# Laying the rows of each weight load in memory in another order

### What is the reference?

```python
h = rms_norm(x, norm_mix_pre)
qa, ka, va, qx, pin, gl = split(h @ w_in)            # 1024 x 5376
oa = window_attention(qa, ka, va, rel_bias, sinks)
mk, mv = split(rms_norm(mem, norm_mem) @ w_mem_kv)   # 1024 x 1024
ox = memory_attention(qx, mk, mv)
op = multiscale_pool(pin, w_map, scale)
merged = gates[0] * (oa @ w_a) + gates[1] * (ox @ w_x) + gates[2] * (op @ w_p)
x = x + rms_norm(merged @ w_out, norm_mix_post)
h = rms_norm(x, norm_ffn_pre)
f = (silu(h @ w_gate) * (h @ w_up)) @ w_down         # d_ff 2816
x = x + rms_norm(f, norm_ffn_post)
```

### Which lines change?

The host stores the rows of each load's block in another order, and the load reads them back in that order, so each partition gets the same data as before. Write the partition as 8a+b, with a from 0 to 15 and b from 0 to 7: before, it came from row 8a+b of the block, and now it comes from row 16b+a. The last three pieces, which come in parts, are left as they were.

```diff
@@ load_run @@
-                rows = weights[P * first:P * (first + n), :].rearrange("(p n) c -> p (n c)", n=n)
+
+                rows = weights[P * first:P * (first + n), :].rearrange("(b a n) c -> a b (n c)", a=16, n=n)
                 sp.dma_start(slots[:, at:at + n, :].rearrange("p n c -> p (n c)"), rows).then_inc(slot_in[at], 16)
@@ weight_pieces @@
-    runs = [np.stack(out[first:first + n], axis=1).reshape(P * n, PIECE) for first, n in RUNS]
+    runs = [np.stack(out[first:first + n], axis=1).reshape(16, 8, n * PIECE).swapaxes(0, 1).reshape(P * n, PIECE) for first, n in RUNS]
     return np.ascontiguousarray(np.concatenate(runs + out[WHOLE:]))
```

### Where does the old version spend its time?

How to read it: one execution, slowest core, us unless ns; L and a number is a source line. 1 busy time by engine, 2 the same in 40 slices (tenths; PEclk the granted TensorE clock), 3 DMA queues, 4 the chain that set the end, 5 groups by cost and what they waited for, 6 DMA issues and landing times.

```text
span 237.7 us, 2804 instructions; the slowest of 8 cores (234.8 to 237.7 us)
## 1 busy us (share of the span) xinstructions
PE 205.1 (86%) x1229; PEld 112.3 (47%) x1229; DVE 29.6 (12%) x64; ACT 31.6 (13%) x78; POOL 8.2 (3%) x24
## 2 busy tenths in 40 slices
PE   1989999999999999996949589969878699957991
PEld 0368855887453363331213156535444355534641
DVE  0520144013300200001230110000000000000002
ACT  4110401001511222110000111301101111100000
POOL 1000115000000000000000000000000000000000
PEclk9999999999999999999797979877888768888886
DMA  7999999999999999999999999999999999999921
GB/s 181 306 309 334 357 324 317 350 345 328 345 334 349 336 328 345 331 358 331 347 336 342 334 352 320 336 336 356 345 345 331 324 339 342 343 343 287 360 77 44
DMA packets 7662, 75.74 MB, mean 319 GB/s; under 512 B 1121, under 2 KB 1121, under 8 KB 2529
## 3 DMA queue, kind: packets, MB, share of 16 engines
q1 hardware_dynamic: 7280, 75.37, 94.3%
q10 hardware_dynamic: 370, 0.19, 0.3%
HBM read 75.29 MB, written 0.26 MB: 318 GB/s over the span
## 4 chain that ended last, share of the span: by engine, by line
issue 40%; PE 40%; DMA 16%; DVE 2%; POOL 0%; ACT 0%; POOLq 0%; ACTq 0%; DVEq 0%
DMA slots<-in_weights 15%; PE z L524 12%; PE u L578 6%; PE s L587 6%; PE z L537 5%; PE s L631 2%; DMA row_in<-in_row 2%; PE u L606 1%; PE t L599 1%; PE t L569 1%; PE u L700 1%; PE s L614 1%; PE s L658 1%; DVE x_own L483 1%; PE t L601 1%
## 5 line engine op out<-in xcount | busy, mean ns | idle before, releaser
L524 PE MATMUL z<-slots,hT 128*64 128x256 f32 x352 | 51.6, 459 | 8.2 <-DMA slots<-in_weights 7.9
L524 PEld LDWEIGHTS z<-slots,hT 128*64 128x64 f32 x352 | 29.0, 164 | 27.5 <-DMA slots<-in_weights 9.5
L524 PE MATMUL z<-slots,xT 128*64 128x512 f32 (+1 forms) x160 | 32.6, 554 | 0.0
L738 PE MATMUL s<-slots,fT 128*64 128x256 f32 x176 | 25.2, 440 | 4.5 <-DMA slots<-in_weights 4.2
L738 PEld LDWEIGHTS s<-slots,fT 128*64 128x64 f32 x176 | 14.9, 155 | 14.4 <-issue 8.3
L524 PEld LDWEIGHTS z<-slots,xT 128*64 128x64 f32 x160 | 10.9, 137 | 17.3 <-issue 16.1
L578 PE MATMUL u<-memT,slots 128*128 128x256 f32 x64 | 14.2, 381 | 0.0
L587 PE MATMUL s<-slots,memT 128*128 128x512 f32 x32 | 14.2, 595 | 0.0
L537 PE MATMUL z<-slots,xT 128*128 128x256 f32 x48 | 12.7, 431 | 0.8 <-DVE xT L372 0.8
L578 PEld LDWEIGHTS u<-memT,slots 128*128 128x128 f32 x64 | 12.0, 190 | 2.4 <-issue 0.8
L289 ACT ACTIVATE z_rows<-z,x_rstd 128x256 f32<-128x256 f32 x11 | 5.2, 473 | 56.5 <-PE z L524 50.5
(11 more groups left out here) (136 smaller groups left out, 117.0 us busy)
## 6 DMA issues: line engine op xcount, KB each, us to landing
slots<-in_weights SPq DMA_DIRECT2D x28, 2048.0 KB, 40.6
slots<-in_weights SPq DMA_DIRECT2D x11, 1024.0 KB, 43.4
slots<-in_weights SPq DMA_DIRECT2D x4, 512.0 KB, 28.6
mem_rows<-in_mem SPq DMA_DIRECT2D x1, 1024.0 KB, 20.6
slots<-in_weights SPq DMA_DIRECT2D x4, 256.0 KB, 21.8
x_rows<-in_x SPq DMA_DIRECT2D x1, 512.0 KB, 3.7
map_w<-in_w_map SPq DMA_DIRECT2D x1, 256.0 KB, 27.3
result<-x_own SPq DMA_DIRECT2D x1, 128.0 KB, 2.4
```

Source lines behind the costliest of these rows:

```text
L524: ins = pe.matmul(dst[CHUNK * b:CHUNK * b + CHUNK, :], rows, w[:, at + size * b:at + size * b + size], start=first, stop=last)
L738: ins = pe.matmul(s[CHUNK * b:CHUNK * b + CHUNK, c, 0:256], fT[:, j, :], w[:, at + apart * b:at + apart * b + 256], start=(j == 0), stop=( ...
```

### What were the times without the change?

| | before |
|---|---|
| time, median of 2 runs | 239.9 us (239.48 to 240.33) |
| the profiled execution's own time | 239.46 us |
| its span on the slowest core | 237.7 us (the cores: 234.8 to 237.7) |
| TensorE matmuls busy | 205.1 us, 86% |
| VectorE, ScalarE, GpSimd busy | 12%, 13%, 3% |
| read from memory by that core | 75.29 MB, 318 GB/s over the span |
| mean granted TensorE clock, slowest core | 0.892 |

### What was expected?

The stream of weights was taken to bound the kernel, at 336 GB/s for 224 us, with about 10 us of work after it. A quarter of a possible 15 us gain gave 239.9 - 4 = 236 us, range 229 to 243.

### Faster or slower?

Run time went up by 45.9%.

The changed kernel took 349.8 us in the median of 11 runs (347.1 to 352.9), against 239.4 us of the kernel before (10 runs, 238.6 to 240.3): 1.459 times as long, with a 95% interval of 1.453 to 1.465. Four of the 11 runs count as slow and are left out of this ratio, though their times, 347.5 to 352.9 us, hardly differ from the others' 347.1 to 352.2. Forecast were 236 us.

The account below looks back on a forecast made before the run.

Parts of the forecast that it names:

- what bounds the kernel: Whole span: the stream of weights, 224 us at 336 GB/s, sets the end near 228 us; about 10 us of work follow.
- Only which rows are read at one time can change.: Weight loads: bytes, packet sizes and each partition's data stay the same; only the rows read together differ.
- The prediction's condition: Weight loads: if each engine serves eight neighbouring partitions, 16 engines read places 128 KB apart before, one 256 KB block after.
- The strongest way to the other side: Weight stream: neighbouring rows crowd memory, rate falls to 317 GB/s, 238 us instead of 224, kernel 254 us; slower chance 0.14.
- the gain from the order: Weight stream: neighbouring rows read together gain 4 us, a quarter of the 15 us that 360 GB/s would give.
- time to spare: TensorE after 100 us: works 16.88 us of each 20 at clock 0.76, so it takes in the 4 us gain.

### Why was the prediction wrong?

It forecast 236 us from 239.9, with a range of 229 to 243, because rows of several engines would be read side by side in memory; the kernel took 349.8 us, 1.459 times as long (1.453 to 1.465).

**The main cause.** Each load's source pattern went from 128 rows in a line to 16 groups of 8 rows, and in that form the stream of weights runs at 222 GB/s while it is under way (75.37 MB in 340 us) instead of 336. The order of the rows in memory isn't what costs the time. With the rows of memory as they were before the change, and only a small gap behind every 8 rows that kept the 16 groups, the kernel took 348.3 us; with the same gap behind every 4 rows, so that there were 32 groups, it took 239.4 us. With the rows in an order as the change has it, and 32 groups of 4 rows, it took 237.0. One number in the pattern, 16 or 32, is worth 109 us.

**Right: what bounds the kernel.** The prediction said that the stream of weights sets the end, and that about 10 us of work follow it. The stream's busy time grew from 224 to 340 us, by 115, and the measured time by 110; some 8 us of work still follow the stream.

**The step that failed:** "Only which rows are read at one time can change." From the fact that each partition gets the same data the prediction took it that each DMA engine does the same work at the place where it writes, and it left the shape of the source pattern out. That was the error: the shape alone took the kernel from 239.4 to 348.3 us. The prediction's condition, that each engine serves eight neighbouring partitions, which no run shows, was carried through for the memory side alone. The strongest way to the other side that it saw, 254 us at 317 GB/s as the rate of the slowest slices, was bounded by rows of a kernel whose loads all had 128 rows in a line, and so couldn't hold this. It was also read too high: the same page has slices of 306, 309 and 287 GB/s with the DMA share at 9 tenths or more. But even 287 would give only about 279 us by that sum.

**What was measured of the mechanism.** All 16 engines were busy for 97% of the span, with the same 7280 packets; a packet took 0.75 us in the mean instead of 0.49. One of 16 KB took 1.25 us in the median instead of 0.66, about twice the 0.61 that the quickest took before, which is what two engines that take turns at one place would give; packets of the loads that weren't changed kept their time. Spreading the rows in memory, 4 KB of gap behind each row or behind every 16, or eight loads interleaved so that neighbours lie 128 KB apart, left the time at 346 to 350 us. Loads cut into eight of 16 partitions, a partition in every 8, with the rows of memory as before and two dimensions, gave 349.1 us and the changed kernel's rates; the same with 16 neighbouring partitions, and so with neighbouring rows of memory, 471 to 512 us; the cutting by columns, over all partitions, 275.7 us. A reading that fits the direction of all of these is that the outermost count deals the partitions to the engines, and that with 16 the engines crowd on part of SBUF where they write. That 16 groups of 8 rows instead of 32 of 4 make the loss is shown. That engines crowd where they write is argued, as is which engine fills which partition: the trace names no engine for a packet.

The Trainium skill has the matching map (SBUF — State Buffer, section on Door 1, the DMA port swizzle): four neighbouring partitions share one of 16 ports, and a transfer that reaches 8 ports tends to about 218 GB/s. By that map 16 partitions, one in every 8, lie on 8 ports. The 212 to 227 GB/s with a partition in every 8 agree with it, and so would the changed kernel's 208 to 225 if its engines wrote such a set at a time; the slices with loads of one piece, 231 to 234, lie above it. For 16 neighbouring partitions, 4 ports, the same table of the Trainium skill gives 104 to 109 GB/s. There the measurement differs: the run here kept 137 to 173 on its slowest core, and more on the others. The Trainium skill also tells (DMA: Bandwidth & Descriptors, section The descriptor swizzle) that in a load of 128 partitions each engine writes one port: 4 partitions and the 4 that lie 32 on. The full rate with groups of 4 rows and the loss with groups of 8 fit that; no run here shows the engines' ports.

**The term that was mis-sized: the gain from the order.** The prediction gave the better order 4 us. With the change's idea in 32 groups of 4 rows the kernel took 237.0 us against 239.1, 0.9925 times as long (0.990 to 0.995): 2 us, half of the 4. In the profiled executions its stream ran at 339 GB/s instead of 336 while under way; the 4 us would have needed 343. In that form it does go the way that was forecast.

**TensorE** was said to have time to spare. It has: its waits for weights grew from 16 to 92 us, and its granted clock fell from 0.89 to 0.81 in the mean, while its busy time grew from 205 to 240 us with the same instructions. Both go with the slower stream: in the two kernels with 32 groups the slowest core's clock was 0.95 and 0.97.

### What carries over to other kernels?

Before a load's pattern is rewritten, look at both of its sides and at the count of the outermost dimension, not only at the bytes and the order in memory; 16 groups of 8 rows and 32 groups of 4 fill the same partitions with the same packets and here differ by 109 us. When a whole stream slows at unchanged packets and with all engines busy, put the old order back in the new form: that one run parts the memory from the shape. A bound for the worst case that is taken from the present trace holds only for what the change leaves alone.

### What did the runs show of the hardware?

- The rate of these loads hardly depended on where the rows lay: with 16 groups, neighbours 16, 20 or 128 KB apart and steps of 256, 260 or 320 KB or 2 MB all gave 346 to 350 us. With 32 groups, gaps of 4 KB gave 239.4 us, and rows of neighbouring groups side by side 237.0.
- Loads of whole rows to 16 neighbouring partitions at a time are slower still than to a partition in every 8: 162 GB/s over the span of the slowest core and 198 on the quickest, against 218, and the cores of one execution then drift apart, 382 to 469 us.
- Cutting the loads by columns, to packets of 1 and 2 KB in 8 times as many loads, cost 32 us (275.7 against 244.0, one run each) at the same bytes.
